# First four adaLN weight chunks: unconverted loads on ScalarE's queue, conversion on VectorE and ScalarE

## What was changed

The four first `w_ada` chunks leave the ring and GpSimd's queue. Each is loaded as fp32 in two halves by ScalarE's queue, all issued at the start, into space that is free then (the arena, `yTm`, `hT`). VectorE converts the first half of each to bf16, ScalarE the second half, into the arena or ring slots 3 and 2. GpSimd's queue starts with `w_rk`, once the second of the four has landed, and the loads that overwrite the borrowed slots wait for the fourth product. TensorE takes the norm statistics before the four products instead of between the first and the second.

```diff
-    order = [(('ada', 0, cc), s) for s, cc in enumerate(FIRST_MODS)]
+    order = []
...
+        arena_bf = arena_t[:, 8192:12288].bitcast(BF16)
+        first_f = [t.rearrange("p (kt c) -> p kt c", kt=8) for t in (
+            arena_t[:, 0:4096], arena_t[:, 4096:8192], yT.rearrange("p a b -> p (a b)").bitcast(F32),
+            hT.rearrange("p a b -> p (a b)").bitcast(F32))]
+        first_b = [t.rearrange("p (kt c) -> p kt c", kt=8) for t in (
+            arena_bf[:, 0:4096], arena_bf[:, 4096:8192], wring[:, 3, :], wring[:, 2, :])]
+        KT = [slice(0, 4), slice(4, 8)]
...
         def pe_mod(e, l, cc):
-            wv = wview(('ada', l, cc)).rearrange("p kt (q g j) -> p kt q g j", q=4, g=4)
-            e.wait_ge(*w_here(('ada', l, cc)))
+            if l == 0 and cc < 4:
+                i = FIRST_MODS.index(cc)
+                wv = first_b[i]
+                e.wait_ge(f_dve.sem, f_dve.at(i))
+                e.wait_ge(f_act.sem, f_act.at(i))
...
         def tensor(e):
             e.wait_ge(const_set.sem, const_set.at())
-            pe_mod(e, 0, FIRST_MODS[0])
             pe_stats(e, 0, 0, 0)
-            for cc in FIRST_MODS[1:]:
+            for cc in FIRST_MODS:
                 pe_mod(e, 0, cc)
...
+        def act_first(e, i):
+            e.wait_ge(f_in[i][1].sem, f_in[i][1].at())
+            e.activation(out=first_b[i][:, KT[1]], in_=first_f[i][:, KT[1]], func=AF.Copy).then_inc(f_act.mark(i), 1)
+
         def scalar(e):
+            for i in range(4):
+                for part in range(2):
+                    e.dma_start(out=first_f[i][:, KT[part]], in_=d_w['ada'][_chunk_row(('ada', 0, FIRST_MODS[i]))][:, part * 2048:(part + 1) * 2048],
+                                max_dma_last_dim=8192).then_inc(f_in[i][part].mark(), 16)
...
             act_rs(e, 0, 0, 0)
+            act_first(e, 0)
             act_decay(e, 0)
+            for i in (1, 2, 3):
+                act_first(e, i)
...
+        def dve_first(e, i):
+            e.wait_ge(f_in[i][0].sem, f_in[i][0].at())
+            e.tensor_copy(out=first_b[i][:, KT[0]], in_=first_f[i][:, KT[0]]).then_inc(f_dve.mark(i), 1)
...
+            dve_first(e, 0)
             dve_pairs(e, 0, 0, 0, 0, 2, 4, 6)
+            dve_first(e, 1)
             dve_decay(e, 0)
-            for cc in FIRST_MODS:
-                dve_mod_fin(e, 0, cc)
+            dve_mod_fin(e, 0, FIRST_MODS[0])
+            dve_first(e, 2)
+            dve_mod_fin(e, 0, FIRST_MODS[1])
+            dve_first(e, 3)
+            dve_mod_fin(e, 0, FIRST_MODS[2])
+            dve_mod_fin(e, 0, FIRST_MODS[3])
...
         def gpsimd(e):
-                if i == 1:
-                    e.wait_ge(x_in[0][4].sem, x_in[0][4].at())
+                if i == 0:
+                    e.wait_ge(f_in[1][1].sem, f_in[1][1].at())
...
         def sync(e):
-            e.wait_ge(*w_here(('ada', 0, FIRST_MODS[3])))
+            e.wait_ge(f_in[3][1].sem, f_in[3][1].at())
```

More of the change, by code:

```diff
@@ L341, in _emit @@
         s0_in = Sig(prog, "s0_in", 16)
+        f_in = [[Sig(prog, "f_in%d_%d" % (i, part), 16) for part in range(2)] for i in range(4)]
         slot_in = [Sig(prog, "slot_in%d" % s, 16) for s in range(NSLOT)]
@@ L344, in _emit @@
         y_out = Sig(prog, "y_out", 16)
+        f_act = Sig(prog, "f_act")
         silu_done = Sig(prog, "silu_done")
@@ L361, in _emit @@
         hs_done = Sig(prog, "hs_done")
+        f_dve = Sig(prog, "f_dve")
         const_set = Sig(prog, "const_set")
@@ L408, in pe_mod @@
         def pe_mod(e, l, cc):
-            wv = wview(('ada', l, cc)).rearrange("p kt (q g j) -> p kt q g j", q=4, g=4)
-            e.wait_ge(*w_here(('ada', l, cc)))
+            if l == 0 and cc < 4:
[3 more added lines that the diff above has]
+                e.wait_ge(f_act.sem, f_act.at(i))
+            else:
+                wv = wview(('ada', l, cc))
+                e.wait_ge(*w_here(('ada', l, cc)))
+            wv = wv.rearrange("p kt (q g j) -> p kt q g j", q=4, g=4)
             if (l, cc) == (0, FIRST_MODS[0]):
@@ L1315, in pool_load @@
                 e.wait_ge(*chunk_read(chunks[before[-1]]))
+            elif chunks[i][0] == 'ada':
+                e.wait_ge(duo.full.sem, duo.full.at('mod', 0, FIRST_MODS[3]))
             e.dma_start(out=wring[:, slot_of[i], 0:n], in_=d_w[name[0]][_chunk_row(name)], max_dma_last_dim=8192).then_inc(
@@ L1364, in gpsimd @@
                 pool_load(e, i)
-                if i == 3:
+                if i == 0:
                     e.dma_start(out=sb[:, rope_cols:NB], in_=d_bf[:, rope_cols:NB]).then_inc(rope_in.mark(), 16)
```

## What the kernel has to compute

```python
def _layer(x, mod, s0, rotate, ...):
    sh1, sc1, ga1, sh2, sc2, ga2 = jnp.split(mod, 6, axis=-1)
    h = _rms_norm(x, g_norm1) * (1.0 + sc1) + sh1
    proj = h @ w_in
    a, uv, p, r = jnp.split(proj, [2 * GROUP_W, 4 * GROUP_W, 5 * GROUP_W], axis=-1)
    # conv module (a), chunked gating (uv), pooling (p), retention (r) -> ya, yb, yc, yd
    x = x + ga1 * (jnp.concatenate([ya, yb, yc, yd], axis=-1) @ w_out)
    h = _rms_norm(x, g_norm2) * (1.0 + sc2) + sh2
    gt, up = jnp.split(h @ w_ffn_in, 2, axis=-1)
    return x + ga2 * ((jax.nn.silu(gt) * up) @ w_ffn_out), s_new

mod = (jax.nn.silu(c) @ w_ada[l] + b_ada[l])[:, None, :]   # w_ada[l]: 1024 x 6144, fp32
```

## Baseline

| | before |
|---|---|
| median of 3 runs | 896.04 us (895.18 to 896.61) |
| the profiled execution | 897.66 us, span 896.1 us on core 7 |
| spans of the 8 cores | 885.4 to 896.1 us |
| TensorE busy | 809.2 us (90%) |
| VectorE / ScalarE busy | 353.3 us (39%) / 293.6 us (33%) |
| TensorE busy in 0 to 50 us of core 7 | 5.3 us |
| TensorE busy in 50 to 80 us of core 7 | 22.6 us |
| share of busy DMA engines, 10 to 50 us | 0.98 to 1.05 |

### Profiler output for the unedited kernel

How to read it: one execution, slowest core, us unless ns; L and a number is a source line. 1 busy time by engine, 2 the same in 40 slices (tenths; PEclk the granted TensorE clock), 3 DMA queues, 4 the chain that set the end, 5 groups by cost and what they waited for, 6 DMA issues and landing times.

```text
span 896.1 us, 13424 instructions; the slowest of 8 cores (885.4 to 896.1 us)
## 1 busy us (share of the span) xinstructions
PE 809.2 (90%) x4824; PEld 365.9 (41%) x4824; DVE 353.3 (39%) x577; ACT 293.6 (33%) x497; POOL 108.8 (12%) x140
## 2 busy tenths in 40 slices
PE   1159899999999789999999989999999999999994
PEld 0113444444444334444444444444444444444442
DVE  3256476455722112122246655544752121211234
ACT  3254252465821111122134225156661111111121
POOL 1010252000000010001110042300000000001100
PEclk9998999999999999999999999999999999999998
DMA  8997777684647769418999193749085735327994
GB/s 191 154 216 121 118 127 116 111 140 96 97 80 119 129 106 170 72 33 136 156 146 173 28 166 81 143 83 162 1 141 98 131 55 94 55 43 130 155 179 144
DMA packets 32510, 105.23 MB, mean 117 GB/s; under 512 B 2240, under 2 KB 2752, under 8 KB 32192
## 3 DMA queue, kind: packets, MB, share of 16 engines
q0 software_dynamic: 26688, 91.82, 62.6%
q1 hardware_dynamic: 5760, 12.55, 4.3%
HBM read 190.94 MB, written 5.24 MB: 219 GB/s over the span
## 4 chain that ended last, share of the span: by engine, by line
PE 74%; DMA 14%; DVE 4%; ACT 3%; issue 3%; SPq 0%; POOL 0%; DVEq 0%; ACTq 0%; POOLq 0%
PE ps L436 39%; PE ps L717 17%; DMA wring<-w_ada 10%; PE ps L542 5%; PE ps L684 4%; PE ps L488 3%; DMA xT_sb<-xT 3%; DMA wring<-w_rq 1%; PE ps L417 1%; ACT hT L768 1%; PE ps L425 1%; PE ps L443 1%; PE ps L564 1%; ACT sqb L755 1%; ACT L874 1%
## 5 line engine op out<-in xcount | busy, mean ns | idle before, releaser
L436 PE MATMUL ps<-hT,wring 128*128 128x512 bf16 x1984 | 447.0, 383 | 13.5 <-DMA wring<-w_rk 8.5
L436 PEld LDWEIGHTS ps<-hT,wring 128*128 128x128 bf16 x1984 | 193.3, 99 | 250.5 <-issue 26.6
L717 PE MATMUL ps<-arena,wring 128*128 128x512 bf16 x704 | 152.6, 379 | 0.0
L1241 DVE TENSOR_TENSOR arena<-ps,arena 128x512 bf16<-128x512 f32 x88 | 60.8, 691 | 232.4 <-PE ps L436 231.6
L957 ACT ACTIVATE arena<-ps 128x512 f32<-128x512 f32 x88 | 52.6, 597 | 247.0 <-PE ps L436 247.0
L717 PEld LDWEIGHTS ps<-arena,wring 128*128 128x128 bf16 x704 | 68.9, 98 | 83.1
L1231 DVE SCALAR_TENSOR_TENSOR xT_sb<-ps,mod,xT_sb 128x512 f32<-128x512 f32 x64 | 48.0, 749 | 130.0 <-PE ps L717 109.9
L755 ACT ACTIVATE sqb<-xT_sb 128x512 bf16<-128x512 f32 x80 | 47.7, 622 | 117.9 <-DVE xT_sb L1231 109.1
L542 PE MATMUL ps<-arena,wring 128*128 128x512 bf16 x248 | 59.0, 380 | 0.0
L684 PE MATMUL ps<-yTm,wring 128*128 128x512 bf16 x256 | 57.6, 379 | 0.0
L417 PE MATMUL ps<-wring,silu_c 128*32 128x128 bf16 x768 | 16.8, 235 | 42.4 <-DMA wring<-w_ada 42.2
(11 more groups left out here) (133 smaller groups left out, 529.9 us busy)
## 6 DMA issues: line engine op xcount, KB each, us to landing
wring<-w_ada POOLq DMA_DIRECT2D x24, 1024.0 KB, 14.7
wring<-w_ffi POOLq DMA_DIRECT2D x22, 1024.0 KB, 10.9
wring<-w_ffo POOLq DMA_DIRECT2D x32, 704.0 KB, 7.7
xT_sb<-xT SPq DMA_DIRECT2D x16, 256.0 KB, 12.1
wring<-w_wo POOLq DMA_DIRECT2D x4, 1024.0 KB, 13.3
yT<-xT_sb SPq DMA_DIRECT2D x16, 256.0 KB, 4.3
wring<-w_dg POOLq DMA_DIRECT2D x4, 992.0 KB, 17.6
wring<-w_rk POOLq DMA_DIRECT2D x2, 1024.0 KB, 21.1
```

The costliest lines, as they stand in the source:

```text
L436: ins = e.matmul(pst[:], lhsT=wv_kt(kt), rhs=hT[:, kt, HS[half]], start=(kt == 0), stop=(kt == 7))
L717: ins = e.matmul(pst[:], lhsT=wv[:, j, :], rhs=act[:, j, HS[half]], start=(j == 0), stop=(j == 21))
L1241: e.tensor_tensor(out=act[:, j, HS[half]], in0=big.of('Up', l, j, half)[:], in1=sgt[:, n % 2, :], op=ALU.mult).then_inc(big.by_dve.mark('U ...
```

## Timing with the edit

Run time went up by 1.7%.

The kernel got slower: 911.43 us median (911.0 to 911.77 us in three of four runs) against 896.33 us (895.18 to 896.62), a ratio of 1.0169 with a 95% interval of 1.0149 to 1.0189, or 15.1 us. One of the four runs, 955.42 us, was disturbed, with four cores at a lower clock; runs of that kind are left out of every ratio and range here, though some medians still hold one.

The account below looks back on a forecast made before the run. The prediction took DMA to bound the first 70 us. Gains of 2.4 us from unconverted loads and 3.5 us from the overlap with x made about 6 us: 896.0 - 6 = 890 us, range 883 to 898.

Parts of the forecast that it names:

- only the last chunk's is exposed: ScalarE's conversions of the w_ada chunks, 2.3 us for 2,048 columns: all but the last were expected to be hidden.
- its strongest way to be slower: Eight loads starve x's first half to 35 us; ScalarE's norm, decay and conversions follow; projections at 52 us, 899 us; slower 0.15.
- The path through `w_rq`: First projections: slack until w_rq, which lands at 63 us instead of 68.8; TensorE then runs as before, ending 6 us earlier.
- each unconverted chunk gets through faster (2.4 us for four): w_ada loads: about 6.1 us per 2 MB unconverted against 6.7 converting, some 0.6 us gained a chunk.
- 3.5 us lost while a converting load and x overlap: First converting chunk beside x: about 3 MB read in 12.5 us, where 340 GB/s would take 9; 3.5 us to gain.
- Fourth chunk at 37 us: The fourth w_ada chunk was expected to land at about 37 us, against 41.9 us before.
- the 6 us forecast: x's second half and w_rq, following the fourth chunk, were expected about 6 us earlier, and the end too.
- the kernel is bound by DMA in its first 70 us: First 70 us: all loads queue for the same full DMA engines, so how fast reads get through is what counts.
- ScalarE's conversion: ScalarE's half of a chunk: 0.60 us for 512 columns, so 2.3 us for its 2,048.

## Looking back

### Why the prediction was wrong

- **Main cause.** The change lost 15 us (911.43 against 896.33) because eight unconverted loads, issued at once, took the DMA engines from the first half of x, and because the work behind x is one row on ScalarE. The last tile of x took 39.0 us and landed at 44.8 us; in the kernel before it was squared at 20.1 us. From there 18.6 us of norm, decay tables, four conversions, products and the first tile of h had to pass before the first projection, which moved from 51.7 to 63.4 us. With three of the four chunks issued only after tiles 4 to 6 of x were there, and nothing else changed, the ratio to the kernel before fell from 1.0169 to 1.0040. With the late x kept but the conversions moved ahead of the norm it was 1.0085.
- **What failed: of the conversions "only the last chunk's is exposed".** The prediction took them as work hidden behind the loads. That holds only if the engine is free when a chunk lands. ScalarE takes its work in program order, and its conversions stand behind the last square of x, so all four were exposed, 4 times 1.9 us: the first two chunks were there by 21.4 us, and ScalarE converted its halves of them at 48.1 and 53.9 us. With the norm and the tables (5.3 us) ScalarE's row ended 14.5 us after the last square had begun, and the last product and the first tile of h took 4 us more.
- **Named, but priced too low.** The prediction did give this mechanism, x starved and ScalarE's row behind it, as its strongest way to be slower, with x at 35 us, the projections at 52 us and 899 us in the end; all slower outcomes got a chance of 0.15. x came at 44.8 us and the projections at 63.4. With the projections 11.4 us later its own sum would have given 910. What the prediction didn't work out was when x lands.
- **What was left out: how queues share.** The prediction added up bytes and let x and the chunks go through in whatever order. The kernel before held the second chunk back until tile 4 of x had landed, and the change dropped that hold. The queues alternate packet for packet (332 and 332 packets in 10 us, 2.38 MB against 0.59 MB). With 1,024 packets of 2 KB in x and 1,024 of 8 KB in the chunks, x could not be there before nearly all of the chunks.
- **The path through `w_rq`.** The prediction let `w_rq`, the second weights of the projections, set the time: there at 63 us instead of 68.8, and the gain reaches the end. `w_rq` did land earlier, at 65.4 us, but nothing waited for it: its first product came at 82.8 us, behind the late first projection. Even in the kernel before TensorE waited only 1.4 us for it.
- **Wrong: each unconverted chunk gets through faster (2.4 us for four).** In 30 to 40 us of the kernel before, with GpSimd's converting queue alone at work, 430 packets were written with 1.63 MB, so twice that, 3.26 MB, was read. With x issued first, in 20 to 30 us, 425 packets of ScalarE's queue read 3.16 MB:
```profile
q0 software_dynamic: 430, 1.63, 103.6%
q10 hardware_dynamic: 425, 3.16, 98.1%
```
  That is 326 GB/s read when converting and 316 when not. The best rates that the prediction compared with, 343 and 357 GB/s, are of 15 to 20 us, when SyncE's loads ran nearly alone (750 packets and 1.72 MB, 344 GB/s). They hold for that queue over 5 us, not for the chunks. The Trainium skill, page "DMA: Bandwidth & Descriptors", section "Issuing engine by pattern", calls the queues of SyncE and ScalarE generally faster than GpSimd's. For these loads the rows show no gain in rate.
- **Over-sized: 3.5 us lost while a converting load and x overlap.** The loss was there: from 3 to 15 us the kernel before read 3.0 MB (0.96 MB of SyncE's queue and twice 1.04 MB), the changed kernel 3.9 MB. But from 15 to 20 us, when x ran alone, the kernel before caught up with 1.8 MB against 1.4. By 20 us it stood at 4.8 to 5.3 MB, at the 320 GB/s of above 1.4 us, and it went to the chunks.
- **Fourth chunk at 37 us.** It came at 44.3 us, later than the 41.9 us before. Queue by queue from 3 to 42 us, first the two of the kernel before, then the three of the kernel after:
```profile
q0 software_dynamic: 1267, 4.43, 76.0%
q1 hardware_dynamic: 1296, 2.75, 24.6%
q10 hardware_dynamic: 1133, 8.27, 63.8%
q1 hardware_dynamic: 1194, 2.16, 20.0%
q0 software_dynamic: 371, 1.09, 16.5%
```
  With GpSimd's part (q0) taken twice, 11.6 MB were read before and 12.6 MB after (11.3 to 12.3 and 12.0 to 12.6 over the cores). So on these cores 1.0 MB more got through, about 3 us' worth, half of the 6 us forecast. The chunks didn't get it: `w_rk`, issued at 21.4 us, now ran beside them instead of behind them, and GpSimd's queue had read 2.2 MB by 42 us, where before it was 0.5 MB beyond its four chunks. The difference of 1.7 MB is about 5 us at that rate (an estimate). `w_rk` was early by that, where nothing waited for it. No run held it back, so this price is not tested.
- **Right:** the kernel is bound by DMA in its first 70 us, and what happens there reaches the end nearly unchanged: 13.7 us at the first product with `w_rq`, 13.4 us at the end. ScalarE's conversion was over-sized, 1.89 us against 2.3.
- **What stays open.** With x issued first the kernel is still 0.40% (0.19 to 0.61) behind. Its trace shows the fourth chunk at 47.4 us, with `w_rk` beside it from 28.3 us, a conversion of 1.9 us behind it, and h setting the pace of the first projection; how much each of these costs was not measured by itself.

### What to carry to other kernels

When loads move to another queue, work out the order in which things land, not only the bytes: here the queues on the same DMA engines took turns by packets, so the queue with short rows lost. A wait that seems to delay a load may be what protects a more urgent one; find what replaces it before it goes. Look at everything that stands in the protected queue: here the tables of the decay came behind x. And a conversion is hidden only if the engine that does it has nothing in front of it in program order that waits for something later.

### What the runs showed of the hardware

- From 10 us on, two or three queues with loads waiting had packets nearly one for one: 332 and 332; 219, 226 and 232; 725 and 721 with equal sizes; 318 and 315 with GpSimd's converting queue against SyncE's. From 3 to 10 us they did not: 130 converting against 340 of SyncE's in the kernel before, 635 against 291 with pieces of 2 KB. That stretch is not explained.
- A converting packet that reads 8 KB and writes 4 KB costs about as much as one that moves 8 KB: 430 of them filled 103.6% of 16 engines for 10 us (0.385 us each), 425 unconverted ones 98.1% (0.369 us each).
- Issuing a DMA can hold ScalarE for long. With 8 KB pieces the last four of its eight issues took 1.04 and 1.56 us in pairs; with 2 KB pieces 15.65 and 8.93 us, and ScalarE did nothing else until 28.9 us. The cause, perhaps a bound on the pieces that can wait in a queue, was not isolated.
